# Output projection of the token mixer from operands split into high and low parts

**Trace summary.** One profiled execution on the slowest core, in us unless ns is written; L12 is line 12 of the kernel. 1 busy time (PEld: TensorE's weight loads), 2 busy tenths in 40 slices (PEclk: granted clock), 3 DMA queues, 4 the chain that ended last, 5 costly groups with the idle time before them and its releaser, 6 DMA issues. The chain is left out here.

```text
span 1807.9 us, 24672 instructions
## 1 busy us (share of the span) xinstructions
PE 1471.4 (81%) x8761; PEld 1201.2 (66%) x8761; DVE 1078.5 (60%) x1476; ACT 720.2 (40%) x1250; POOL 585.2 (32%) x830
## 2 busy tenths in 40 slices
PE   3859999599763889999999999599964999999940
PEld 1448887588542778888988888345544787777730
DVE  1359888225272556555655565456634898888827
ACT  1241112111233445444544443122310887878724
POOL 0051111200115665556445530111100344343415
PEclk8879999799675899999999999899965999999975
DMA  9811110220233323323232221531141799999825
GB/s 366 326 47 47 35 35 12 70 73 0 102 141 74 74 57 71 71 59 71 60 70 59 60 52 31 193 131 58 53 175 68 267 373 375 366 355 344 342 97 218
DMA packets 203820, 247.63 MB, mean 137 GB/s; under 512 B 77780, under 2 KB 160568, under 8 KB 190904
## 3 DMA queue, kind: packets, MB, share of 16 engines
q1 hardware_dynamic: 192560, 224.47, 36.8%
q0 software_dynamic: 9664, 17.32, 2.6%
q10 hardware_dynamic: 1480, 4.31, 0.6%
HBM read 212.33 MB, written 51.55 MB: 146 GB/s over the span
## 5 line engine op out<-in xcount | busy, mean ns | idle before, releaser
L554 DVE SCALAR_TENSOR_TENSOR kvr<-zp,convw,kvr 128x1024 f32 (+1 forms) x96 | 140.5, 1464 | 12.7 <-DVE kvr L554 1.1
L472 PE MATMUL psZ<-hl,wh 128*128 128x512 f32 (+1 forms) x360 | 125.4, 348 | 0.0
L1671 PE MATMUL ps6Y<-wo,oT 128*128 128x512 f32 x256 | 114.3, 605 | 3.2 <-issue 2.1
L438 POOL TENSOR_TENSOR wl<-wr,wh 128x1024 fp32r<-128x1024 f32 x15 | 39.9, 2658 | 238.2 <-ACT wh L496 238.2
L627 PE MATMUL psA<-wa,hT 128*128 128x256 f32 x512 | 113.1, 385 | 2.8 <-DMA wa<-in_w_in 2.8
L627 PEld LDWEIGHTS psA<-wa,hT 128*128 128x128 f32 x512 | 98.8, 193 | 17.1 <-DMA wa<-in_w_in 3.2
L2145 PE MATMUL ps8G<-whi,hgTh 128*128 128x512 f32 x264 | 107.8, 408 | 0.9 <-DVE wgul L2251 0.9
L2147 PE MATMUL ps8G<-whi,hgTl 128*128 128x512 f32 x264 | 105.0, 398 | 0.0
L2146 PE MATMUL ps8G<-wgul,hgTh 128*128 128x512 f32 x264 | 104.8, 397 | 0.0
L2251 DVE TENSOR_TENSOR wgul<-wgu,whi 128x2048 fp32r<-128x2048 f32 x33 | 75.7, 2294 | 42.3 <-ACT whi L2198 42.3
L1250 DVE COPY_PREDICATED xl<-cst,ps5T 128x256 f32<-128x256 uint32 x120 | 52.9, 441 | 75.2 <-PE ps5T L1050 75.2
(11 more groups left out here) (348 smaller groups left out, 4110.7 us busy)
## 6 DMA issues: line engine op xcount, KB each, us to landing
wgu<-in_w_gate SPq DMA_DIRECT2D x33, 1024.0 KB, 7.4
wgu<-in_w_up SPq DMA_DIRECT2D x33, 1024.0 KB, 16.1
wd<-in_w_down SPq DMA_DIRECT2D x33, 1024.0 KB, 16.9
wm<-in_w_mod SPq DMA_DIRECT2D x12, 2048.0 KB, 15.3
scratch_low<-lTe SPq DMA_DIRECT2D x40, 256.0 KB, 2.3
lTa<-scratch_low SPq DMA_DIRECT2D x40, 256.0 KB, 2.9
yp<-scratch_ypair SPq DMA_DIRECT2D x16, 512.0 KB, 11.0
wr<-in_w_in SPq DMA_DIRECT2D x15, 512.0 KB, 4.0
```

The lines of the kernel that those rows point to most:

```text
L472: pe.matmul(psZ[b][:, q, at:at + n], wh[b][:, k, :], lo, start=False, stop=False)
L554: ins = dve.scalar_tensor_tensor(out=og, in0=src, scalar=w, in1=og, op0=ALU.mult, op1=ALU.add)
L1671: last = pe.matmul(psY[:, n, :], oT[t % 2][:, k, :], wo[:, k, n * 512:(n + 1) * 512], start=(k == 0), stop=(k == KT - 1))
```

**Starting point.**

- median of three runs: 1812.41 us
- the profiled execution, its own time: 1809.7 us
- its span: 1807.9 us
- PE busy, all of the span: 1471.4 us (81%)
- DVE busy, all of the span: 1078.5 us (60%)
- L1671, the projection: PE busy, instructions: 114.3 us, 256
- the stage's first instruction, the projection's first: at 1148.63 us, at 1174.8 us
- 1284 to 1303 us: PE, DVE, ACT busy of 19.00 us, granted clock: 18.58, 11.88, 5.32 us, 1.00
- 1163 to 1175 us: PE busy of 12.00 us, granted clock, DMA: 1.49 us, 0.63, 413 GB/s
- 1175 to 1181 us: PE busy of 6.00 us, granted clock: 6.00 us, 0.60
- L2251, a low part 128x2048 in the experts' stage: mean of one on DVE: 2294 ns

**Reference program.**

```python
def token_mixer(h, p, width, states0):
    z = h @ p["w_in"]
    ...
    return jnp.concatenate([out_a, out_b], axis=-1) @ p["w_out"], finals

def reference(...):
    ...
    y, _ = token_mixer(h, p, GRID_W, states)      # (1, 1024, 1024)
    x = x + gate1 * rms_norm(y, g_post1[layer])
    h = modulate(rms_norm(x, g_pre2[layer]), shift2, scale2)
    x = x + gate2 * rms_norm(hier_moe(h, p), g_post2[layer])
    return x
```

**Patch.**

`w_out` is loaded first, in four quarters with a semaphore each; ScalarE copies each quarter to its high part `woh`, and VectorE and GpSimd subtract two quarters each to make the low part `wol`, which takes the place of `wo`. ScalarE's copy of a tile's transposed input gives the high part `oT`, and a new subtraction on VectorE, `low(t)`, gives `oTl`; it stands behind `post(t - 1)` and `logits(t - 2)` in VectorE's order. The projection becomes 48 fp32r matmuls of 512 columns in place of 16 fp32 ones, and waits for `oTl`. The residual input is loaded two tiles at a time.

```diff
--- before.py
+++ after.py
@@ -1557,7 +1557,10 @@
         g2row = sb(top, "g2row", [P, D])
         logit = sb(top, "logit", [P, TL, 36])
         with ExitStack() as c6:
+            wo_at = -(-nc.sbuf_base // 32) * 32
             wo = sb(c6, "wo", [P, KT, D])
+            wol = nc.alloc_sbuf_tensor_at("wol", [P, KT, D], F32R, offset=wo_at)
+            woh = sb(c6, "woh", [P, KT, D], F32R)
             sgb = sb(c6, "sgb", [P, NTOK])
             og = sb(c6, "og", [P, BW])
             lnx = sb(c6, "lnx", [P, 2, BW])
@@ -1574,7 +1577,8 @@
             st6 = sb(c6, "st6", [P, 6, 8])
             rs6 = sb(c6, "rs6", [P, TL, 8])
             bs = sb(c6, "bs", [P, TL, 8])
-            oT = [sb(c6, f"oT{i}", [P, KT, P]) for i in range(2)]
+            oT = [sb(c6, f"oT{i}", [P, KT, P], F32R) for i in range(2)]
+            oTl = [sb(c6, f"oTl{i}", [P, KT, P], F32R) for i in range(2)]
...
...
+            s_wo = [sem(c6, f"s6_wo{i}") for i in range(4)]
             s_yin = [sem(c6, f"s6_yin{i}") for i in range(2)]
-            s_xin = sem(c6, "s6_xin")
+            s_xin = [sem(c6, f"s6_xin{i}") for i in range(TL // 2)]
             s_st = [sem(c6, f"s6_st{i}") for i in range(2)]
             block = c6.enter_context(nc.Block())
             NPAR = 8
 
             @block.sync
             def _(sp):
+                wout = a["w_out"][0].rearrange("(k p) n -> p k n", p=P)
+                for i in range(4):
+                    sp.dma_start(wo[:, 2 * i:2 * i + 2, :], wout[:, 2 * i:2 * i + 2, :]).then_inc(s_wo[i], 16)
                 sp.dma_start(sgb[:, CTX:], scratch["sg"][:, CTX:]).then_inc(S["par"], 16)
                 sp.dma_start(og[:, :], a["outgate_up"][0]).then_inc(S["par"], 16)
                 for i, n in enumerate(("lnx_g", "lnx_b")):
@@ -1607,9 +1615,9 @@
                     rows = slice(t * P, (t + 1) * P)
                     for dst, src in ((yin[t % 2][:, 0, :], "yf"), (yin[t % 2][:, 1, :], "yb"), (oin[t % 2][:, :], "oA")):
                         sp.dma_start(dst, scratch[src][rows, :]).then_inc(s_yin[t % 2], 16)
-                    if t == 1:
-                        sp.dma_start(wo[:, :, :], a["w_out"][0].rearrange("(k p) n -> p k n", p=P)).then_inc(S["wo"], 16)
-                        sp.dma_start(x1[:, :, :], a["x"][0].rearrange("(t p) d -> p t d", p=P)).then_inc(s_xin, 16)
+                    if t % 2:
+                        src = a["x"][0, (t - 1) * P:(t + 1) * P, :].rearrange("(t p) d -> p t d", p=P)
+                        sp.dma_start(x1[:, t - 1:t + 1, :], src).then_inc(s_xin[t // 2], 16)
 
             @block.gpsimd
             def _(gp):
@@ -1629,8 +1637,17 @@
                     gp.wait_ge(S["pch"], t + 2)
                     gp.tensor_tensor(bv[:, :], bv[:, :], lnx[:, 1, :], ALU.add).then_inc(S["bv"], 1)
 
+                def low_weight(i):
+
+                    gp.wait_ge(S["woh"], i + 1)
+                    gp.tensor_tensor(wol[:, 2 * i:2 * i + 2, :], wo[:, 2 * i:2 * i + 2, :], woh[:, 2 * i:2 * i + 2, :].bitcast(F32),
+                                     ALU.subtract).then_inc(S["wog"], 1)
+
+                low_weight(1)
                 gp.wait_ge(S["par"], 16 * NPAR)
-                for t in range(TL):
+                bonus(0)
+                low_weight(3)
+                for t in range(1, TL):
                     bonus(t)
 
             @block.tensor
@@ -1651,7 +1668,7 @@
                               stop=True).then_inc(S["gate"], 1)
                     pe.wait_ge(s_yin[t % 2], 48 * (t // 2 + 1))
                     if t:
-                        pe.wait_ge(S["oT"], t)
+                        pe.wait_ge(S["oTl"], t)
                     for k in range(4):
                         pe.transpose(psO[:, k, :], oin[t % 2][:, k * P:(k + 1) * P], ident)
                     pe.wait_ge(S["ob"], t + 1)
@@ -1662,14 +1679,24 @@
                 def project(t):
                     pe.wait_ge(S["oT"], t + 1)
                     if t == 0:
-                        pe.wait_ge(S["wo"], 16)
                         pe.wait_ge(S["row"], 8)
                     else:
                         pe.wait_ge(S["x1a"], t)
-                    for n in range(2):
-                        for k in range(KT):
-                            last = pe.matmul(psY[:, n, :], oT[t % 2][:, k, :], wo[:, k, n * 512:(n + 1) * 512],
-                                             start=(k == 0), stop=(k == KT - 1))
+                    for k in range(KT):
+                        if t == 0:
+                            if k in (0, 4):
+                                pe.wait_ge(S["wov"], k // 4 + 1)
+                            if k in (2, 6):
+                                pe.wait_ge(S["wog"], (k - 2) // 4 + 1)
+                        if k == 0:
+                            pe.wait_ge(S["oTl"], t + 1)
+                        for n in range(2):
+                            cols = slice(n * 512, (n + 1) * 512)
+                            pe.matmul(psY[:, n, :], oT[t % 2][:, k, :], woh[:, k, cols], start=(k == 0), stop=False)
+                            pe.matmul(psY[:, n, :], oT[t % 2][:, k, :], wol[:, k, cols], start=False, stop=False)
+                        for n in range(2):
+                            cols = slice(n * 512, (n + 1) * 512)
+                            last = pe.matmul(psY[:, n, :], oTl[t % 2][:, k, :], woh[:, k, cols], start=False, stop=(k == KT - 1))
                     last.then_inc(S["y"], 1)
 
                 def turn_h2(t):
@@ -1738,6 +1765,13 @@
                     act.activation(h2T[:, :, :], psH[:, :, :], ACT.Copy).then_inc(S["h2T"], 1)
                     act.dma_start(scratch["h2"][t * P:(t + 1) * P, :], h2[t % 2][:, :]).then_inc(s_st[t % 2], 16)
 
+                def high_weight(i):
+
+                    act.wait_ge(s_wo[i], 16)
+                    act.activation(woh[:, 2 * i:2 * i + 2, :], wo[:, 2 * i:2 * i + 2, :], ACT.Copy).then_inc(S["woh"], 1)
+
+                for i in range(4):
+                    high_weight(i)
                 pre(0)
                 turned(0)
                 pre(1)
@@ -1807,8 +1841,8 @@
                                              scalar=rs6[:, t, 2:3], in1=g1row[:, :], op0=ALU.mult,
                                              op1=ALU.mult).then_inc(S["x1a"], 1)
                     dve.wait_ge(S["x1a"], t + 1)
-                    if t == 0:
-                        dve.wait_ge(s_xin, 16)
+                    if t % 2 == 0:
+                        dve.wait_ge(s_xin[t // 2], 16)
                     dve.tensor_tensor(x1[:, t, :], x1[:, t, :], h2[t % 2][:, :], ALU.add).then_inc(S["x1"], 1)
 
                 def modulated(t):
@@ -1818,12 +1852,29 @@
                                                      in1=r2row[:, :], op0=ALU.mult, op1=ALU.mult))
                     dve.tensor_tensor(h2[t % 2][:, :], h2[t % 2][:, :], s2row[:, :], ALU.add).then_inc(S["h2"], 1)
 
+                def low_weight(i):
+
+                    dve.wait_ge(S["woh"], i + 1)
+                    dve.tensor_tensor(wol[:, 2 * i:2 * i + 2, :], wo[:, 2 * i:2 * i + 2, :], woh[:, 2 * i:2 * i + 2, :].bitcast(F32),
+                                      ALU.subtract).then_inc(S["wov"], 1)
+
+                def low(t):
+
+                    dve.wait_ge(S["oT"], t + 1)
+                    if t >= 2:
+                        dve.wait_ge(S["y"], t - 1)
+                    dve.tensor_tensor(oTl[t % 2][:, :, :], psO[:, :, :], oT[t % 2][:, :, :].bitcast(F32),
+                                      ALU.subtract).then_inc(S["oTl"], 1)
+
                 def logits(t):
                     dve.wait_ge(S["lg"], t + 1)
                     dve.tensor_tensor(logit[:, t, :], psL[:, :], brt[:, :], ALU.add).then_inc(S["lge"], 1)
 
+                low_weight(0)
                 pre(0)
+                low_weight(2)
                 scaled(0)
+                low(0)
                 pre(1)
                 for t in range(TL):
                     if t + 1 < TL:
@@ -1831,6 +1882,8 @@
                     post(t)
                     if t:
                         logits(t - 1)
+                    if t + 1 < TL:
+                        low(t + 1)
                     if t + 2 < TL:
                         pre(t + 2)
                     modulated(t)
```

More of the change, by code:

```diff
@@ L1586, in program @@
                 "par", "wo", "row", "diag", "rps", "gate", "a", "std1", "var1", "ob", "tr", "oT", "y", "ssq", "std2", "x1a",
-                "x1", "ssq3", "std3", "h2a", "h2", "tr2", "h2T", "lg", "lge", "ch", "bv", "st", "rd", "pch", "sqa", "ysum")}
+                "x1", "ssq3", "std3", "h2a", "h2", "tr2", "h2T", "lg", "lge", "ch", "bv", "st", "rd", "pch", "sqa", "ysum", "oTl", "woh", "wov", "wog")}
+            s_wo = [sem(c6, f"s6_wo{i}") for i in range(4)]
             s_yin = [sem(c6, f"s6_yin{i}") for i in range(2)]
-            s_xin = sem(c6, "s6_xin")
+            s_xin = [sem(c6, f"s6_xin{i}") for i in range(TL // 2)]
             s_st = [sem(c6, f"s6_st{i}") for i in range(2)]
```

**After the run.** Change in run time: +1.4%.

The changed kernel takes 1836.45 us (median of four runs, 1832.9 to 1842.93) against 1812.55 us before (four runs): a ratio of 1.0136, 95% interval 1.0103 to 1.0168, or about 24 us slower. Forecast were 1819 us and at most 1828 us.

A forecast was written before the change was run, and what follows sets the result against it. The prediction took TensorE to bound the stage in its middle. It summed +7 us (start) + 6 x 0.1 - 0.8 us (steady tiles) to about +7 us, 1819 us, range 1809 to 1828 us.

The forecast's parts named there:

- Passes and their spacing: Steady projection on TensorE: 48 fp32r passes 0.23 us apart take 11.1 us where 13.7 us stood, 2.6 us less a tile.
- The wait: Before each steady projection: TensorE waits for the low part, made on VectorE after the previous tile's residual add, 2.7 us new.
- A steady tile so gains nothing (about +0.1 us): Steady tiles: 2.6 us saved on passes against 2.7 us of new wait, about +0.1 us in each of six tiles.
- the 0.8 us of gain: Last tile: the residual add has GpSimd quiet beside it, so this tile gains 0.8 us.
- The start: First tile: inputs about 7 us later behind 4 MB of weights, VectorE work added, first projection ends 7 us later.
- The sum: Whole kernel: +7 (start) + 6 x 0.1 - 0.8 (steady tiles), about +7 us, giving 1819 us.

**Why the prediction was wrong.**

The main cause of the slowdown is the new wait for the low part of the tile's input. VectorE makes it only behind the residual add of the tile before, so TensorE idles 2.5 us ahead of most of the eight projections (4.1 us ahead of the second, 1.6 us ahead of the last), and behind 2.5 us of idle time its granted clock falls to about 0.5 for some 3 us. With the low part alone moved ahead of the residual add the kernel took 1816.2 us and not 1836.5 us, and the seven periods from the first projection's end to the eighth's took 123.2 us and not 140.0 us (130.1 us before the change). With the low part and its wait added alone to the fp32 kernel it took 1849.2 us, 38 us more than before, at the same idle time and with the same fall of the clock. The second cause is the order of the loads: alone it made the kernel before 8 us slower, 1818.8 us.

- **Passes and their spacing: right.** 48 fp32r passes 0.23 us apart were to take 11.1 us where 32 fp32 ones took 13.7 us. At full clock a projection takes 11.3 us after the change. The Trainium skill, in "TensorE: Matmul & The Clock Gate", section "Wait — 56ns, not 53.3ns?", puts back-to-back matmuls of 512 columns 215.7 ns apart at the full clock and 426.7 ns at the half. The trace agrees on the half with 0.43 us; at the full clock the fp32r passes are 0.23 us apart, somewhat more, and the measured figure decides.
- **The wait: right in size.** The projection was to start 2.7 us later than in the kernel before. From the end of one projection to the start of the next it was 4.95 us and is 7.62 us, 2.67 us more.
- **"A steady tile so gains nothing (about +0.1 us)": this step failed.** It priced the new idle time as idle time only, and took all 48 passes at the full clock. The clock fell, and the projection took 12.8 us, 1.55 us more. A steady period so went from 18.76 to 20.45 us, 1.7 us and not 0.1 us more, and the seven periods together took 9.9 us more (the first of them 2.3 us), where about nothing was forecast. The one period in which the clock held, the last, went from 18.77 to 17.99 us: the 0.8 us of gain that was forecast for it.
- **The start: right in kind, too small.** The first projection was to end 7 us later and ended 11.9 us later. The first inputs came 9.1 us later, forecast at 7 us: the forecast counted 10 us of weight transfers, partly into an idle queue. In the trace the delay lies in the issue: one small load behind the weights held the queue for 8.8 us, and the inputs were issued 10.9 us later. The way from the inputs to the first projection grew by 6.5 us (12.2 to 18.7 us), where a subtraction of 2.3 us, "perhaps slowed", and one of 1.3 us were counted: the first took 5.87 us beside GpSimd's own of 4.94 us. The first projection itself was 3.7 us shorter, forecast at 3 us. Moving VectorE's subtraction out of the chain did not help (1836.7 us): the scaling beside GpSimd's subtraction then took 3.58 us for 0.69 us.
- **The sum** was +7 us and the stage grew by 21.9 us: 11.9 us at the start, 9.9 us in the periods. With the low part early the periods were 6.9 us shorter than before the change, with it late 9.9 us longer: its place in VectorE's order makes 16.8 us. The direction was right, the size was more than three times too small.

The Trainium skill, in "SBUF — State Buffer", section "Who interferes with whom", says that a VectorE operation with two SBUF inputs contends with a GpSimd operation that reads SBUF. The traces agree: the residual add took 2.12 us with GpSimd at work, and 1.22 us when the low part, which reads PSUM, was put in its place and it ran after GpSimd was done. The low part itself took 1.21 us in the late place, with GpSimd idle, and 1.23 us in the early one, with GpSimd at work for half of it.

Open: how much of the start could be had back. With the load order alone changed, the way from the inputs to the first projection took 11.2 us and the projection 15.8 us; in the changed kernel they took 18.7 us and 12.6 us. In the trace the 7.5 us more on the way are VectorE's subtraction on the weights (5.3 us), the scaling slowed behind it (0.8 us) and the wait for the low part (1.4 us). A kernel with GpSimd's subtraction out of the way as well, and the split with the loads in the old order, were not tried.

**What to carry to other kernels.**

An idle stretch of TensorE is to be priced twice when it falls between dense bursts: its length, and what the clock may take from the next burst, which was 1.55 us for 2.5 us of idle time here and 2.5 us in the fp32 kernel. When an operand gets one more step on another engine, put that step ahead of everything in this engine's order that the matmul does not wait for; here that one move made the kernel 20 us faster, 16.8 us of it in the seven periods of the stage. Even so it stayed 5 us slower than before the change, as the start still cost more than the projections saved. Loads that are large but needed late do not belong ahead of small ones that start the chain: here the inputs were issued 10.9 us later.

**What was not expected of the hardware.**

- The clock fell behind 2.5 us of idle time, and in the kernel with the early low part it fell once even behind 0.76 us, in the second period, and then it held at 1.00 through five periods with the same 0.76 us. With 1.6 us of idle time it held in the last period of the changed kernel and fell in the last of the fp32 kernel with the wait alone (0.50 in the 3 us after it). So the length of the idle stretch alone does not decide it; what else does, these runs do not show.
- The low stretch cost the fp32 projection 2.5 us (16.3 against 13.8 us from its start to the next operation) and the split one 1.55 us (12.8 against 11.3 us).
- The issue of a load of 128 KB took 8.4 to 8.8 us on the queue in all four kernels that had the 4 MB of weights ahead of it, and 0.9 to 1.0 us when they were not.
